# Hybrid encoder layer on eight cores: DMA transposes, two score bursts and a new PSUM plan in the main stage

## The edit

Four parts, all in the main stage. (1) The transposes of xn, of abn and abc together (now one tile AB of 640 columns) and of mrg become three DMA transposes a tile, issued by the SyncE queue from SBUF to SBUF; the TensorE transposes and their copies out of PSUM are gone. (2) The 12 pairs of window scores (and 3 half pairs for the fifth key tile) are issued as a burst of 8 and a burst of the rest, in four banks, and the exponentials read whole banks (128x512) instead of 128x384. (3) The memory query is written block-diagonally into a zeroed tile, so that the memory scores are 4 matmuls of 128 rows by 256 columns instead of 8 of 64 rows by 128 columns. (4) The banks are dealt anew: two for gates, one for branches, one (BX) for the projections and the output, four for scores, which between the bursts also take v, the memory q, the Fourier gate and the attention outputs. The order of the lists of all engines follows; the sum of squares for tile f+1 is now taken an iteration earlier, and the ring of transposed x has 5 slots instead of 6.

```diff
-        BG, BY, BS, X0, X1b, X2 = (0, 1), 2, (3, 4), 5, 6, 7
+        BG, BY, BX = (0, 1), 2, 3
+        BS = ((4, 5), (6, 7))
...
         def pe_main(pe):
...
                 pe_unit(pe, i, 0)
                 if M:
-                    pe.wait_ge(m_gc, i + 1)
-                    pe.wait_ge(m_e, 2 * CEV[i + 1])
+                    pe.wait_ge(m_e, CEX[i + 1])
...
-                if O:
-                    W(pe, m_a, 4 * i)
-                    W(pe, m_gn, cap(i + 1))
-                    for k in range(8):
-                        mm = pe.transpose(out=bkt[X1b][:, k * 128:(k + 1) * 128], in_=MG[:, k * 128:(k + 1) * 128], identity=ident)
-                    mm.then_inc(m_mt, 1)
                 if A:
-                    W(pe, m_abn, i + 1)
-                    W(pe, m_ht, n + 1)
+                    W(pe, m_gc, i + 1)
+                    W(pe, m_ht, 16 * (n + 1))
...
-                    mmf(pe, X2, HT[n % 6], OFF['q'], 3).then_inc(m_qp, 1)
-                if M:
-                    pe.wait_ge(m_abn, i + 1)
-                    W(pe, m_mte, i)
-                    for c in range(3):
-                        mm = pe.transpose(out=bkT[X1b][:, c, :], in_=ABN[:, c * 128:(c + 1) * 128], identity=ident)
-                    mm.then_inc(m_abnt, 1)
+                    mmf(pe, BX, HT[n % 5], OFF['q'], 3).then_inc(m_qp, 1)
                 pe_unit(pe, i, 1)
...
+                    for unit in range(8):
+                        mm = pe_score(pe, n, unit // 3, unit % 3)
+                    mm.then_inc(m_s, 1)
+                if F:
+                    W(pe, m_q, n + 1)
+                    W(pe, m_ht, 16 * (f + 1))
...
+                    mmf(pe, BX, HT[f % 5], OFF['k'], 3).then_inc(m_kp, 1)
                 pe_unit(pe, i, 2)
                 if O:
...
+                    pe.wait_ge(m_mt, 16 * i)
+                    pe_out(pe, i - 1, 0)
+                pe_unit(pe, i, 3)
                 if A:
...
+                    for unit in range(8, 12):
+                        mm = pe_score(pe, n, unit // 3, unit % 3)
...
+                    mm.then_inc(m_s, 1)
+                if O:
+                    W(pe, m_r, 2 * i - 1)
+                    pe_out(pe, i - 1, 1)
+                pe_unit(pe, i, 4)
...
-                            for par in range(2):
-                                c0 = (hp * 2 + ck) * 128
-                                mm = pe.matmul(bk[BS[par]][:, c0:c0 + 128], lhsT=KM[64 * par:64 * par + 64, hp, ck * 128:(ck + 1) * 128], rhs=QC[64 * par:64 * par + 64, hp * 128:(hp + 1) * 128], start=True, stop=True)
+                            mm = pe.matmul(bk[BS[0][hp]][:, ck * 256:(ck + 1) * 256], lhsT=KM[:, hp, ck * 128:(ck + 1) * 128], rhs=QC[:, hp, :, :].rearrange("p a q -> p (a q)"), start=True, stop=True)
...
         def act_main(act):
...
-                    act.activation(out=MTP, in_=bkt[X1b], func=AF.Copy).then_inc(m_mte, 1)
...
+                    for ab in range(2):
+                        for par in range(2):
+                            act.activation(out=PN[:, par, 4 * ab:4 * ab + 4, :].rearrange("p u q -> p (u q)"), in_=bk[BS[par][ab]], func=AF.Exp, scale=0.125).then_inc(m_e, 1)
...
         def dve_main(dve):
...
-                    dve.tensor_copy(out=HT[f % 6], in_=bkT[X0]).then_inc(m_ht, 1)
...
         def sp_main(sp):
...
             for i in OFFS:
                 f = i + 4
+                if i >= 1:
+                    sp.wait_ge(m_a, 4 * i)
+                    W(sp, m_o, 2 * (i - 1))
+                    sp.dma_start_transpose(out=MTP, in_=MG).then_inc(m_mt, 16)
+                if f < NT_ALL:
+                    sp.wait_ge(m_xn, f + 1)
+                    W(sp, m_g, 6 * (f - 5) + 6)
+                    sp.dma_start_transpose(out=HT[f % 5], in_=XN).then_inc(m_ht, 16)
+                if f + 1 < NT_ALL:
+                    sp_xe(sp, f + 1)
+                if 0 <= i < NT_ALL:
+                    sp.wait_ge(m_abn, i + 1)
+                    sp.wait_ge(m_abc, i + 1)
+                    W(sp, m_y, 6 * i)
+                    sp.dma_start_transpose(out=ABT, in_=AB).then_inc(m_abt, 16)
                 if i + 2 < NT_ALL and i + 2 >= 0:
                     sp_yb(sp, i + 2)
```

More of the change, by code:

```diff
@@ L108 @@
 CTAU = [sum(NTAU[:g]) for g in range(NT_ALL + 1)]
-CEV = [sum(NTAU[:g]) + g for g in range(NT_ALL + 1)]
+CEX = [sum(2 * NTAU[k] for k in range(g)) for g in range(NT_ALL + 1)]
 STG_W = 1376
@@ L243, in build_nc @@
         THC = at('thc', o_G + 47104, [128, 256], F32)
-        ABN = at('abn', o_G + 48128, [128, 384], BF16)
-        ABC = at('abc', o_G + 48896, [128, 256], BF16)
+        AB = at('ab', o_G + 48128, [128, 640], BF16)
         KT = ring('kT', [o_WP + 768 * i for i in range(7)], [128, 3, 128], BF16)
@@ L248, in build_nc @@
         FT = at('FT', o_Y + 28672, [128, 3, 128], BF16)
-        NTt = at('NT', o_Y + 29440, [128, 3, 128], BF16)
-        CTt = at('CT', o_Y + 30208, [128, 2, 128], BF16)
+        ABT = at('abT', o_Y + 29440, [128, 5, 128], BF16)
         YB = ring('ybuf', [o_Y + 30720, o_Y + 31488], [128, 384], BF16)
-        QC = at('qcT', o_Y + 32256, [128, 256], BF16)
+        QC = at('qcT', o_R + 32768 - 10240, [128, 2, 2, 128], BF16)
         XE = at('xe', o_R, [128, D], F32)
         XL = ring('xl', [o_R + 4096, o_R + 8192], [128, D], F32)
[L255 to L259, removed]
+        HT = ring('hT', [o_R + 12288 + 2048 * i for i in range(5)], [128, 8, 128], BF16)
+        XN = at('xn', o_R + 23552, [128, D], BF16)
+        MG = at('mrg', o_R + 25600, [128, D], BF16)
+        MTP = at('mT', o_R + 27648, [128, 8, 128], BF16)
+        PC = at('Pc', o_R + 29696, [128, 2, 2, 2, 128], BF16)
         TA = ring('ta', [o_ST, o_ST + 2048], [128, 512], F32)
         TR = ring('tr', [o_ST + 4096, o_ST + 6144], [128, 512], F32)
-        P4 = ring('Pn', [o_ST + 8192 + 1536 * i for i in range(4)], [128, 6, 128], BF16)
+        PN = at('Pn', o_ST + 8192, [128, 2, 12, 128], BF16)
         P5 = at('P5', o_ST + 14336, [128, 6, 128], BF16)
@@ L290, in build_nc @@
         m_gfp, m_gft, m_gf, m_ft = sem('gf_proj'), sem('gf_tanh'), sem('gf_silu'), sem('ft_done')
-        m_rdn, m_nmn, m_abn, m_abnt, m_nt = sem('rdn'), sem('nmn'), sem('abn'), sem('abn_transposed'), sem('nt_out')
-        m_rdc, m_nmc, m_abc, m_abct, m_ct = sem('rdc'), sem('nmc'), sem('abc'), sem('abc_transposed'), sem('ct_out')
+        m_rdn, m_nmn, m_abn = sem('rdn'), sem('nmn'), sem('abn')
+        m_rdc, m_nmc, m_abc, m_abt = sem('rdc'), sem('nmc'), sem('abc'), sem('abT_landed')
         m_g, m_t, m_y, m_m, m_a = sem('gm_proj'), sem('gm_tanh'), sem('branch_proj'), sem('gated'), sem('gated_added')
-        m_mt, m_mte, m_o, m_r = sem('mrg_transposed'), sem('mT_out'), sem('out_proj'), sem('residual_added')
+        m_mt, m_o, m_r = sem('mT_landed'), sem('out_proj'), sem('residual_added')
+        s_qc0 = sem('qc_zero')
         m_fsq, m_fep, m_frs, m_fin = sem('f_square'), sem('f_eps'), sem('f_rstd'), sem('final_scaled')
@@ L691, in pool_spectral @@
             pool.memset(P5, 0.0).then_inc(s_p5, 1)
+            pool.wait_ge(f_pe, B_END)
+            pool.memset(QC, 0.0).then_inc(s_qc0, 1)
         def x_load(sp, u):
@@ L822, in pe_unit, with pe_score, pe_out @@
             mm.then_inc(m_y, 1)
-        def pe_score(pe, n, idx):
+        def pe_score(pe, n, x, hp):
             taus = _taus(n)
[L826 to L834, removed]
-                for par in range(2):
-                    mm = pe.matmul(bk[BS[par]][0:m, hp * n1:(hp + 1) * n1], lhsT=KT[tau % 7][64 * par:64 * par + 64, hp, 0:m], rhs=QT[64 * par:64 * par + 64, hp * 128 + qo:hp * 128 + qo + n1], start=True, stop=True)
-            mm.then_inc(m_s, 1)
+            tau = taus[x]
+            m, qo, n1 = (64, 64, 64) if x == 4 else (128, 0, 128)
+            unit = 3 * x + hp
+            for par in range(2):
+                bank = BS[par][1] if x == 4 or 4 <= unit < 8 else BS[par][0]
+                c0 = hp * 64 if x == 4 else (unit % 4) * 128
+                mm = pe.matmul(bk[bank][0:m, c0:c0 + n1], lhsT=KT[tau % 7][64 * par:64 * par + 64, hp, 0:m], rhs=QT[64 * par:64 * par + 64, hp * 128 + qo:hp * 128 + qo + n1], start=True, stop=True)
+            return mm
+        def pe_out(pe, i, half):
+            for k in range(8):
+                mm = pe.matmul(bk[BX], lhsT=MTP[:, k, :], rhs=Wo[:, k, half * 512:(half + 1) * 512], start=(k == 0), stop=(k == 7))
+            mm.then_inc(m_o, 1)
         def pe_main(pe):
@@ L874, in pe_main @@
-                pe_unit(pe, i, 1)
[L875 to L880, removed]
-                if A:
[L882 to L887, removed]
+                    mmf(pe, BX, HT[n % 5], OFF['q'], 3).then_inc(m_qp, 1)
@@ new lines, in pe_main @@
+                pe_unit(pe, i, 1)
+                if A:
+                    W(pe, m_q, n + 1)
+                    W(pe, m_k, _taus(n)[2] + 1)
+                    W(pe, m_e, CEX[n])
+                    W(pe, m_abc, i + 1)
+                    W(pe, m_gf, i + 1)
```

(184 more changed lines are left out.)

148 lines of the change are left out of this document (29 added, 119 removed).

## The program it belongs to

```python
h = rmsnorm(x, g_norm); z = h @ w_in                     # 1024 -> 5888 columns
u_f, gate_f, qkv_na, gate_na, q_ca, gate_ca, g_merge = split(z)
y_f  = (Re(FFT2(u_f)) * silu(gate_f)) @ w_f_out           # 384 -> 1024
o_na = softmax(q k' / 8 + bias, 8 x 16 window) v          # 6 heads of 64
y_na = (o_na * silu(gate_na)) @ w_na_out                  # 384 -> 1024
o_ca = softmax(q_ca k_mem' / 8) v_mem                     # 4 heads of 64, 256 memory tokens
y_ca = (o_ca * silu(gate_ca)) @ w_ca_out                  # 256 -> 1024
merged = sum over the three branches of sigmoid(g_b) * y_b
y = rmsnorm(x + merged @ w_out, g_final)
```

## Where the time went without the edit

| | us |
|---|---|
| median of 3 runs | 5086.69 (5081.91 to 5097.93) |
| the profiled execution's own time | 5079.81 |
| its span on the slowest core | 5078.3 |
| span of the eight cores | 5068.4 to 5078.3 |
| TensorE matmul busy | 4361.6 (86%) |
| VectorE busy | 2608.1 (51%) |
| ScalarE busy | 2387.6 (47%) |

### Profiler output for the unedited kernel

One profiled execution on the slowest core, in us unless ns is written; L12 is line 12 of the kernel. 1 busy time (PEld: TensorE's weight loads), 2 busy tenths in 40 slices (PEclk: granted clock), 3 DMA queues, 4 the chain that ended last, 5 costly groups with the idle time before them and its releaser, 6 DMA issues.

```text
span 5078.3 us, 114220 instructions; the slowest of 8 cores (5068.4 to 5078.3 us)
## 1 busy us (share of the span) xinstructions
PE 4361.6 (86%) x39497; PEld 2636.6 (52%) x40008; DVE 2608.1 (51%) x4801; ACT 2387.6 (47%) x4508; POOL 318.9 (6%) x532
## 2 busy tenths in 40 slices
PE   4444656239999999999999999999999999999998
PEld 2222433125555555555555555555555555555554
DVE  2211444225555555555555555555555555555555
ACT  3333666324444444444444444444444444444443
POOL 1111111000000000000000000000000000000000
PEclk7656888569999999999999999999999999999999
DMA  4222344641111111111111111111111111111111
GB/s 114 83 66 71 94 145 139 194 165 50 57 59 56 54 55 58 54 54 54 55 59 58 55 54 61 54 54 54 54 59 58 55 57 58 54 54 54 54 53 42
DMA packets 142103, 353.15 MB, mean 70 GB/s; under 512 B 62056, under 2 KB 65000, under 8 KB 140776
## 3 DMA queue, kind: packets, MB, share of 16 engines
q1 hardware_dynamic: 123120, 278.69, 17.4%
q0 software_dynamic: 18432, 67.12, 3.2%
HBM read 265.15 MB, written 80.62 MB: 68 GB/s over the span
## 4 chain that ended last, share of the span: by engine, by line
PE 81%; issue 6%; ACT 4%; DVE 4%; DMA 4%; POOL 0%; ACTq 0%; DVEq 0%; SPq 0%; POOLq 0%
PE ps L793 34%; PE ps L799 13%; PE ps L821 8%; PE ps L364 4%; PE ps L879 4%; PE ps L892 4%; PE ps L836 3%; ACT xn L447 2%; PE ps L948 2%; PE ps L356 2%; DVE xn L461 1%; DMA stg<-w_in 1%; PE ps L902 1%; DMA yT<-Yst 1%; PE ps L860 1%
## 5 line engine op out<-in xcount | busy, mean ns | idle before, releaser
L793 PE MATMUL ps<-Win,hT 128*128 128x512 bf16 (+2 forms) x8710 | 1852.8, 355 | 40.1 <-issue 20.1
L793 PEld LDWEIGHTS ps<-Win,hT 128*128 128x128 bf16 x9216 | 846.9, 98 | 746.7 <-issue 2.4
L799 PE MATMUL ps<-hT,Win 128*128 128x128 bf16 x11264 | 697.8, 220 | 37.4 <-DVE abn L1101 32.0
L799 PEld LDWEIGHTS ps<-hT,Win 128*128 128x128 bf16 x11264 | 657.9, 98 | 102.6 <-issue 56.6
L978 ACT ACTIVATE Pn<-ps 128x384 bf16<-128x384 f32 x1024 | 445.7, 488 | 522.0 <-PE ps L836 521.4
L1057 DVE SCALAR_TENSOR_TENSOR tr<-tr,ps 128x512 f32<-128x512 f32 x512 | 350.8, 685 | 390.0 <-ACT tr L967 389.9
L967 ACT ACTIVATE tr<-ps 128x512 f32<-128x512 f32 x512 | 305.6, 597 | 380.2 <-PE ps L793 380.0
L356 PE MATMUL ps<-ident,xn 128*128 128x128 bf16 x1072 | 115.4, 274 | 398.0 <-DVE xn L461 397.7
L453 ACT ACTIVATE Dsp<-ps 128x392 bf16<-128x392 f32 x128 | 243.8, 1909 | 372.7 <-PE ps L364 370.0
L356 PEld LDWEIGHTS ps<-ident,xn 128*128 128x128 bf16 x1072 | 89.5, 123 | 453.6 <-issue 453.3
L1057 DVE SCALAR_TENSOR_TENSOR ta<-ta,ps 128x512 f32<-128x512 f32 x256 | 174.7, 682 | 266.9 <-ACT ta L967 266.9
(11 more groups left out here) (126 smaller groups left out, 5524.8 us busy)
## 6 DMA issues: line engine op xcount, KB each, us to landing
x<-xp SPq DMA_DIRECT2D x64, 512.0 KB, 4.2
x<-xs SPq DMA_DIRECT2D x64, 512.0 KB, 3.7
xe<-xp SPq DMA_DIRECT2D x64, 512.0 KB, 3.3
xl<-xp SPq DMA_DIRECT2D x64, 512.0 KB, 3.3
yp<-xl POOLq DMA_DIRECT2D x64, 512.0 KB, 2.9
xe<-xs SPq DMA_DIRECT2D x64, 512.0 KB, 3.3
xl<-xs SPq DMA_DIRECT2D x64, 512.0 KB, 3.3
ys<-xl POOLq DMA_DIRECT2D x64, 512.0 KB, 2.9
```

Source lines behind the costliest of these rows:

```text
L793: mm = pe.matmul(bk[bank][:, 0:n_], lhsT=h[:, k, :], rhs=Win[k][:, col:col + n_], start=(k == 0), stop=(k == 7))
L799: mm = pe.matmul(bk[bank][:, ch * 128:(ch + 1) * 128], lhsT=Win[k][:, col + ch * 128:col + (ch + 1) * 128], rhs=h[:, k, :], start=(k == 0) ...
```

## Timing with the edit

The kernel now needs 5.9% less time.

The changed kernel takes 4788.81 us (median of four executions) against 5086.69 before. Over the executions in which no die's clock was held back, as all times from here on, it takes 4786.96 to 4790.47 us, which gives a ratio of 0.9409 with a 95% interval of 0.9384 to 0.9434, or 300 us less. The profiled execution took 4786.96 us, its span on the slowest core is 4785.3 us, and the eight cores lie between 4778.3 and 4785.3.

What follows compares the result with a forecast made beforehand. TensorE was taken to bound the main stage; transposes (1.16 us) and the abn wait (0.23) gave 1.4 us for each of 128 tiles, 178 us, less some 20 us, forecasting 4930 us, between 4870 and 5130.

Steps and rivals of the forecast that it cites:

- TensorE bounds the main stage: Main stage: TensorE is the limit, busy 97.71 us in 100, gaining only by less work or fewer waits.
- The price of the transposes: TensorE, each tile: removing 21 transposes of 128x128 at 55 ns each saves about 1.16 us.
- The latency that could have undone it: Key projection: 256 KB transposes take 7 us or more, serialize, add 3 us waits; about 5290 us; chance of slower 0.24.
- keep about the same columns: TensorE's scores and memory scores: columns stay about the same; no saving was counted for them.
- the wait that was counted: Ahead of the query projection: the wait for abn, 0.23 us in the tile viewed, goes because the query has its own bank.
- the 20 us taken off for stray waits and a longer start and end: Whole pipeline: some 20 us of the 178 us gain is lost to a longer start and end and stray waits.

## Review

### Why the prediction was right about the sign and too small

Forecast were 4930 us, between 4870 and 5130; measured were 4788.81, a ratio to before of 0.9409. The gain is some 300 us where 157 were forecast, because the transposes are only half of it. The main cause, shown: TensorE, which sets the pace of every tile, loses 2.39 us of 30.93 a tile, over 128 tiles. They split so (the runs with transposes put back and with score groups cut started from the changed kernel with plain copies for transposing transfers, which took 4786.58 us and had its period of 28.54 us):

| of each tile, us | by what it is known | |
|---|---|---|
| 21 transposes | putting them back in as extra work: period 29.72 against 28.54 | 1.18 |
| five score groups joined to two | cutting the bursts into five again: 29.08 against 28.54 | 0.53 |
| query projection's wait until VectorE has read its bank for the gated window output (abn) | 0.84 to 0.86 us from the merged transposes' start to its own, less 8 x 56 ns; gone once VectorE's order was changed | 0.40 |
| memory scores' wait for their banks | 1.17 us after the memory gate projection's start; 0.97 in tiles without a fifth key tile | 0.20 |
| probability-value matmuls' wait for the fifth key tile's mask | 0.43 us after the memory scores' start; 0.33 in tiles without a fifth key tile | 0.10 |
| sum (2.39 measured) | | 2.41 |

The first two are shown by runs of their own. The three waits are read from the traces. In the old kernel, moving VectorE's addition of epsilon behind the window output took the 0.40 away and saved 0.27 of it (5046.2 to 5049.2 us); moving the fifth key tile's scores forward took the 0.20 away and saved nothing (5086.96 us), since the mask or another bank took the time up. That the changed kernel loses all three without a successor is seen in its trace, where TensorE has no wait left, and in the sum. Which part of it does so, the new banks or the new order of the lists, no run separates; nor have the block-diagonal memory scores and the wider exponentials a run of their own.

Point by point. That TensorE bounds the main stage (97.71 us busy in 100) was right. The price of the transposes, 1.16 us a tile from 55 ns a matmul, was right: 1.18. The latency that could have undone it did not: the 256 KB transposes land in 2.7 and 2.8 us in the median, 5.9 at most, not 7 or more, and the key projection starts 5.8 us after its transpose is issued.

The step that failed is the sentence that the scores "keep about the same columns", taken to mean the same time and so put at nothing. The columns did stay, but the scores stood in five groups and each extra group costs 0.18 us. Cut into five again, they made the kernel 64 us slower. For the memory scores the sentence held: 8 matmuls of 64 rows take 0.33 us and 0.09 ahead of them, 4 block-diagonal ones of 256 columns 0.43. The Trainium skill, "TensorEngine Tiling (Array Packing)", section Key Properties, says that a change of tiling mode drains the engine. The runs agree with it, at 0.18 us for a group of 64-row scores put between matmuls of 128 rows.

The second step is the wait that was counted, and the two that were not. The wait for abn was taken as 0.23 us from the idle time that the view marks, but the distance between starts gives 0.40, since the idle time is counted from the modelled end of the last matmul. The 0.20 us of the memory scores and the 0.10 of the mask were not seen at all. With the 0.53 of the score groups the forecast missed 1.00 us a tile, 128 us in all. And of the 20 us taken off for stray waits and a longer start and end, about 9 came, at the start and end.

That the whole change is more than its transposes was shown from the other side too: with the three transfers alone (as plain copies), in the kernel before and with its banks, the time was 4985.8 us, a third of the gain. The merged transposes had stood ahead of the query projection, and without them it waited longer for the same bank: it started 1.09 us after the work before it, as long as with them, instead of 0.25 in the changed kernel. The transfers need that wait gone to pay in full.

### What to carry to other kernels

On an engine that is 98% busy, look for the rest of the gain in the distance from one group's start to the next, against the same matmul in a full stream: the idle time that a view marks hides waits shorter than a matmul's modelled tail (0.16 us here), and shortens longer ones by as much. Work that stands in front of a wait is free; moving it elsewhere pays only once the wait is gone too. Put matmuls of another row shape together.

### What the runs showed of the hardware

- A DMA transpose from SBUF to SBUF of 128x1024 in 16 bits lands in 2.7 to 2.8 us in the median of 128, beside other traffic, 5.9 at most, and holds the SyncE queue for 1.23 us; a plain copy of the same block lands in 2.3 us.
- Pairs of 64-row scores in a burst of 16 take 35 ns a matmul of 128 columns, in groups of 6 45 ns; a 128-row one takes 56 ns. A 64-row group starts some 0.10 us later behind 128-row matmuls than their columns take (0.33 us for four of 128 columns in the run with five score groups, against 0.22 in a stream).
